# A mixture-of-experts trunk: two of three token groups of an expert on 64 stationary columns

### Which function is being tuned?

```python
def moe_swiglu(x, w_router, b_router, w1, w3, w2):
    t = x.reshape(b * s, d)                       # 256 x 1024
    logits = jnp.dot(t, w_router) + b_router
    top_val, top_idx = lax.top_k(logits, TOP_K)   # 2 of 8
    top_w = jax.nn.softmax(top_val, axis=-1)
    gates = jnp.sum(jax.nn.one_hot(top_idx, N_EXPERTS) * top_w[..., None], axis=1)
    out = jnp.zeros_like(t)
    for e in range(N_EXPERTS):
        he = jax.nn.silu(t @ w1[e]) * (t @ w3[e])           # 1024 -> 3584
        out = out + gates[:, e:e + 1] * (he @ w2[e])        # 3584 -> 1024
    return out
```

### What does the change do?

`wide_of(n)` becomes `wide_groups(n)`, how many of an expert's groups go the wide way: none in the first, two in all others. In the third, fifth and seventh expert (n = 2, 4, 6) the first two groups so have 64 stationary columns, in `up` and in the PAIR block of `down`; the third group keeps its four narrow tiles. Within each row block of `up`, two wide groups are followed by the narrow third; in each strip of `down`, three wide rows by three narrow, one by one, three by three. `pick` takes a first partition and a range of slots, so that 9 picks on 32 or 64 columns replace 12 on 32. The code behind the conditional takes the wide form too; it does not run.

```diff
--- before.py
+++ after.py
@@ -541,9 +541,11 @@
 
         WIDE, WIDE_COLS = 2 * STRIP, PART // 2
 
-        def wide_of(n):
-
-            return groups_of(n) == 2
+        WIDE_GROUPS = 2
+
+        def wide_groups(n):
+
+            return 0 if isinstance(n, int) and n == 0 else WIDE_GROUPS
 
         def wide_sums(g):
 
@@ -1341,18 +1343,20 @@
                     else:
                         gate = sorted_gates[:, :, SORTED_AT[e], :] if number else gates[:, :, 0, :]
 
-                    def pick(j, g, at):
+                    def pick(first, slots, at):
+
                         for i in range(TT):
-                            ins = pe.matmul(ps[j * STRIP:(j + 1) * STRIP, 7, at:at + 2], sel[:, c, i, g * STRIP:(g + 1) * STRIP],
-                                            gate[:, i, :], start=i == 0, stop=i == TT - 1, tile_position=(0, j * STRIP))
+                            ins = pe.matmul(ps[first:first + len(slots), 7, at:at + 2], sel[:, c, i, slots[0]:slots[-1] + 1],
+                                            gate[:, i, :], start=i == 0, stop=i == TT - 1, tile_position=(0, first))
                         return ins
 
+                    pick(0, range(STRIP), SEQ + 4)
+                    pick(STRIP, range(STRIP), SEQ + 4)
+                    pick(P // 2, range(STRIP, CAP), SEQ + 4)
+                    for h in range(2):
+                        pick(h * P // 2, range(2 * STRIP), SEQ + 2 * PAIR)
                     for j in range(STRIPS):
-                        pick(j, max(j - 1, 0), SEQ + 4)
-                    for j in range(STRIPS):
-                        pick(j, j % 2, SEQ + 2 * PAIR)
-                    for j in range(STRIPS):
-                        pick(j, 2, SEQ + 2 * THIRD).then_inc(slots_picked, 1)
+                        pick(j * STRIP, range(2 * STRIP, CAP), SEQ + 2 * THIRD).then_inc(slots_picked, 1)
 
                 def turn_in(number):
 
@@ -1373,13 +1377,13 @@
                                 pe.wait_ge((in_act, in_dve)[g], held(pe, n + 1))
                             if first_unit == M_W3 and k == 0:
                                 pe.wait_ge(silu_ready, g_base + (g + 1))
-                            if wide_of(n):
+                            if g < wide_groups(n):
                                 for b in range(2):
                                     for s in range(2):
                                         ins = pe.matmul(ps[s * WIDE:(s + 1) * WIDE, 2 * g + b, 0:WIDE_COLS], in_x[:, k, 0:WIDE],
                                                         ring_cols(first_unit + k, (2 * s + g) * PART + b * WIDE_COLS, WIDE_COLS),
                                                         start=k == 0, stop=k == KD - 1, tile_position=(0, s * WIDE))
-                                        if g or k == KD - 1:
+                                        if g == many - 1 or k == KD - 1:
                                             ins.then_inc(strip_used[2 * b + s], 1)
                                 continue
                             for b, (at, wide) in enumerate(PIECES):
@@ -1470,6 +1474,14 @@
                                          start=strip == 0 and r == 0, stop=strip == STRIPS - 1 and r == RUN - 1,
                                          tile_position=(0, j * STRIP))
 
+                    def third_rows(rows, strip, u, done_after):
+
+                        for r in rows:
+                            for j in range(STRIPS):
+                                ins = block_product(THIRD, r, strip, j, u + (r > MID_ROW - j // 2))
+                                if r == rows[-1] and j in done_after:
+                                    ins.then_inc(strip_used[j], 1)
+
                     def after_strip(strip):
 
                         if strip == 0 and static and 0 < n < E - 1:
@@ -1485,14 +1497,14 @@
 
                         for h in range(2):
                             u = M_W2 + 2 * strip + (r > MID_ROW - h)
-                            marked = r == RUN - 1 or r == MID_ROW - h
+                            marked = many == WIDE_GROUPS and (r == RUN - 1 or r == MID_ROW - h)
                             a = strip % 2 * PART + r * P + strip // 2 * WIDE
                             c0 = r * D + h * HALF_COLS - (u - M_W2) % 2 * HALF_RUN
                             wide = HALF_COLS // 2 if marked else HALF_COLS
                             for i, at in enumerate(range(0, HALF_COLS, wide)):
                                 ins = pe.matmul(ps[h * WIDE:(h + 1) * WIDE, out_bank(n, PAIR), at:at + wide], hT[:, a:a + WIDE],
                                                 ring_cols(u, c0 + at, wide), start=strip == 0 and r == 0 and at == 0,
-                                                stop=strip == STRIPS - 1 and r == RUN - 1 and at > 0, tile_position=(0, h * WIDE))
+                                                stop=strip == STRIPS - 1 and r == RUN - 1 and at + wide == HALF_COLS, tile_position=(0, h * WIDE))
                                 if marked:
                                     ins.then_inc(strip_used[2 * h + i], 1)
 
@@ -1503,15 +1515,24 @@
                     for strip in range(STRIPS):
                         u = M_W2 + 2 * strip
                         landed(u)
-                        if wide_of(n):
+                        if wide_groups(n):
+                            thirds = many - WIDE_GROUPS
                             pe.wait_ge(hT_ready, g_base + 2)
                             for r in range(MID_ROW):
                                 wide_row(r, strip)
+                            if thirds:
+                                pe.wait_ge(hT_ready, g_base + 3)
+                                third_rows(range(0, MID_ROW), strip, u, range(STRIPS // 2, STRIPS))
                             landed(u + 1)
-                            for r in range(MID_ROW, RUN):
-                                if n == E - 1 and strip == STRIPS - 1 and r > MID_ROW + 1:
+                            if thirds:
+                                wide_row(MID_ROW, strip)
+                                third_rows(range(MID_ROW, MID_ROW + 1), strip, u, range(0, STRIPS // 2))
+                            for r in range(MID_ROW + thirds, RUN):
+                                if static and n == E - 1 and strip == STRIPS - 1 and r > MID_ROW + 1:
                                     pe.wait_ge(last_landed[r - MID_ROW - 2], 16)
                                 wide_row(r, strip)
+                            if thirds:
+                                third_rows(range(MID_ROW + 1, RUN), strip, u, range(STRIPS))
                             after_strip(strip)
                             continue
                         for block in range(blocks_of(n)):
@@ -2578,7 +2599,7 @@
                 def mult(g):
                     strips_past(dve, u_base + (past(M_W3 + KD - 2, many) + g + 1))
                     dve.wait_ge(silu_ready, g_base + (g + 1))
-                    h, sums = (wide_rows(g), wide_sums(g)) if wide_of(n) else (e_h[:, g * PART:(g + 1) * PART], group_sums(g))
+                    h, sums = (wide_rows(g), wide_sums(g)) if g < wide_groups(n) else (e_h[:, g * PART:(g + 1) * PART], group_sums(g))
                     dve.tensor_tensor(h, h, sums, ALU.mult).then_inc(h_ready, 1)
 
                 if not static:
```

### What did one profiled run look like?

One profiled execution on the slowest core, in us unless ns is written; L12 is line 12 of the kernel. 1 busy time (PEld: TensorE's weight loads), 2 busy tenths in 40 slices (PEclk: granted clock), 3 DMA queues, 4 the chain that ended last, 5 costly groups with the idle time before them and its releaser, 6 DMA issues.

```text
span 1200.8 us, 21122 instructions
## 1 busy us (share of the span) xinstructions
PE 1171.2 (98%) x9420; PEld 679.8 (57%) x9421; DVE 348.9 (29%) x605; ACT 262.8 (22%) x396; POOL 58.6 (5%) x114
## 2 busy tenths in 40 slices
PE   8999999999999999999999999999999799999998
PEld 8888888888997444434434434544443353444334
DVE  6977876666995101001001000100100010010000
ACT  5785344344781010000000000000000000000000
POOL 5401300000001000000000000000000000000000
PEclk9999999999999999999999999999999899999999
DMA  7559665564149999999999999999999999999995
GB/s 245 184 171 316 212 200 184 187 199 141 43 178 422 428 423 391 387 425 429 433 425 423 431 430 427 427 428 428 424 432 425 432 427 429 431 423 429 424 426 240
DMA packets 66351, 419.06 MB, mean 349 GB/s; under 512 B 4627, under 2 KB 39056, under 8 KB 50385
## 3 DMA queue, kind: packets, MB, share of 16 engines
q1 hardware_dynamic: 64240, 414.21, 84.9%
q0 software_dynamic: 2016, 3.46, 0.8%
HBM read 417.45 MB, written 2.10 MB: 349 GB/s over the span
## 4 chain that ended last, share of the span: by engine, by line
PE 87%; DMA 7%; ACT 2%; DVE 2%; issue 1%; POOL 0%; SPq 0%; DVEq 0%; ACTq 0%
PE ps L1387 23%; PE ps L1379 14%; PE ps L1469 12%; PE ps L1116 7%; DMA w_pair<-in_moe_w_dram 7%; PE ps L1493 7%; PE ps L833 5%; PE ps L835 5%; PE ps L834 5%; PE ps L1121 3%; PE ps L1415 1%; ACT expert_h L1954 1%; PE ps L1402 1%; PE ps L1361 1%; PE ps L1425 0%
## 5 line engine op out<-in xcount | busy, mean ns | idle before, releaser
L1387 PE MATMUL ps<-w_pair,expert_in 128*32 128x384 f32 (+1 forms) x2688 | 255.7, 539 | 3.9 <-DMA w_pair<-in_moe_w_dram 2.7
L1387 PEld LDWEIGHTS ps<-w_pair,expert_in 128*32 128x32 f32 x2688 | 100.1, 110 | 153.9 <-issue 147.0
L1379 PE MATMUL ps<-w_pair,expert_in 128*64 128x448 f32 x896 | 175.1, 547 | 4.6 <-DMA w_pair<-in_moe_w_dram 4.6
L1998 DVE TENSOR_TENSOR w_lo<-w_raw,w_hi 128x2048 fp32r<-128x2048 f32 (+2 forms) x63 | 127.5, 2050 | 35.7 <-ACT w_hi L1569 35.6
L1379 PEld LDWEIGHTS ps<-w_pair,expert_in 128*64 128x64 f32 x896 | 63.5, 138 | 111.0 <-issue 104.8
L1116 PE MATMUL ps<-act_both,w_hi 128*128 128x512 f32 x352 | 122.5, 396 | 0.0
L1469 PE MATMUL ps<-w_pair,expert_h 128*32 128x512 f32 (+1 forms) x1344 | 109.8, 486 | 0.9 <-ACT expert_h L1954 0.9
L1569 ACT ACTIVATE w_hi<-w_raw 128x2048 fp32r<-128x2048 f32 (+2 forms) x62 | 104.4, 1718 | 4.4 <-DMA w_raw<-in_mla_w_kvb_dram 2.4
L2582 DVE TENSOR_TENSOR expert_h<-expert_h,ps 128x896 f32<-128x896 f32 x20 | 21.8, 1088 | 275.1 <-PE ps L1379 140.1
L1121 PE MATMUL ps<-act_both,w_lo 128*128 128x256 f32 x352 | 91.3, 280 | 0.0
L1469 PEld LDWEIGHTS ps<-w_pair,expert_h 128*32 128x32 f32 x1344 | 47.5, 110 | 63.0 <-issue 51.8
(11 more groups left out here) (403 smaller groups left out, 1404.9 us busy)
## 6 DMA issues: line engine op xcount, KB each, us to landing
w_pair<-in_moe_w_dram SPq DMA_DIRECT2D x59, 3584.0 KB, 34.4
w_pair<-in_moe_w_dram SPq DMA_DIRECT2D x42, 1792.0 KB, 12.5
w_raw<-in_ffn_w_dram SPq DMA_DIRECT2D x33, 1024.0 KB, 5.5
w_ring<-in_moe_w_dram SPq DMA_DIRECT2D x16, 1792.0 KB
w_raw<-in_lru_w_in_dram SPq DMA_DIRECT2D x8, 1024.0 KB, 5.5
w_ring_low<-in_moe_w_dram SPq DMA_DIRECT2D x8, 896.0 KB
w_ring_high<-in_moe_w_dram SPq DMA_DIRECT2D x8, 896.0 KB
w_ring_high<-in_moe_w_dram SPq DMA_DIRECT2D x7, 1024.0 KB
```

Source lines behind the costliest of these rows:

```text
L1379: ins = pe.matmul(ps[s * WIDE:(s + 1) * WIDE, 2 * g + b, 0:WIDE_COLS], in_x[:, k, 0:WIDE], ring_cols(first_unit + k, (2 * s + g) * PART + ...
L1387: ins = pe.matmul(ps[j * STRIP:(j + 1) * STRIP, 2 * g + b, 0:wide], in_x[:, k, g * STRIP:(g + 1) * STRIP], ring_cols(first_unit + k, j * P ...
L1998: dve.tensor_tensor(w_lo[s][:, 0:w], raw[s][:, 0:w], w_hi[h][:, 0:w].bitcast(F32), ALU.subtract).then_inc(lo_ready, 1)
```

### How fast was the old version?

| what | us |
|---|---|
| median of 3 runs | 1204.32 (1202.08 to 1204.84) |
| span of the profiled execution | 1200.8 |
| TensorE busy | 1171.2 (98%) |
| VectorE, ScalarE, GpSimd busy | 348.9, 262.8, 58.6 |
| instructions, all engines | 21122 |
| mean granted TensorE clock | 0.997 |

### Faster or slower?

Change in run time: +0.91%.

The changed kernel takes 1214.38 us (median; 1214.22 to 1214.69), the kernel before beside it 1203.2 us (1201.1 to 1204.84). The ratio is 1.0091, 95% interval 1.0079 to 1.0103: slower by 0.9%, 11.2 us.

A forecast was written before the change was run, and what follows sets the result against it. TensorE was taken to lag the loads in three-group experts and overtake them in two-group ones, starving 11.9 us. Switches add 23.8, pauses absorb 11.9: span 1200.8 to 1212.7, plus 3.5 to the median, 1216.3 us (1211 to 1223).

The forecast's parts named there:

- the 3.5 us added to the span: Whole program: the median of the runs, 1204.3, lies 3.5 us above the profiled span; the same distance was assumed after.
- The products themselves, 0: `up` and `down`: narrow and wide products take the same time a group, and fewer instructions save nothing visible; 0 us.
- The price of a switch, 0.16 and 0.12 us: TensorE: going from 32 to 64 stationary columns costs 0.16 us, from 64 to 32 0.12 us.
- The sum 7.4 us an expert: Each changed expert: 25 more switches to 64 columns and 28 more to 32, 4.0 + 3.4 us on TensorE.
- The picks, 0 beside their switches: Picks: between 1.2 us saved by fewer records and 1.6 us lost to longer chains along a tile; taken as 0.
- Sum 23.8 us on TensorE: All eight experts: 12.8 + 10.7 us for added switches, and 0.3 for nine that now lead from 128 columns to 64.
- The pauses take 11.9 of it: Fourth, sixth and seventh expert: TensorE's starvation of 11.9 us is filled by the added work, leaving +11.9 us.
- One reading: Kernel before, after 1000.01 us: nothing waits for a load any more.
- The estimate of the lead: Loads ahead of TensorE: 28.7 us at 501.84, with the change never 0, so all three pauses go; good to some 5 us.
- rival of free switches: Switches between two column tilings cost nothing in mid-stream, TensorE starves as before: 1204.3, or 1203.1 us at best; chance 0.04.
- that of paying instructions: Changed experts: 368 fewer records each save up to 0.01 us apiece, 3.7 us reaching the end, 1200.6 us; chance 0.02.
- that of pauses that stay: Ends of two-group experts: loads stall on a full ring and pauses return; 1228.1 us if all, 1220 with a third; chance 0.10.

The follow-up runs named there:

- old picks: The changed kernel with the 12 picks on 32 columns of the kernel before: 1212.19 us, ratio to the kernel before 1.0090.
- Third only: Kernel before, with two groups on 64 columns in the third expert too, the fifth and seventh staying narrow, picks of before: 1202.0 us, ratio 0.9998.
- seventh only: Kernel before, with two groups on 64 columns in the seventh expert too, the third and fifth staying narrow, picks of before: 1209.66 us, ratio 1.0058.
- just-filled: Against the kernel before: third expert wide in `up` and `down`, fifth in `up` alone, seventh narrow, picks of before: 1201.99 us, ratio 0.9994.
- wide in `up` alone: The changed kernel with `down` of the third, fifth and seventh expert narrow as before: 1207.11 us, ratio to the kernel before 1.0035.
- fewer-switches run: The changed kernel with the narrow group first in `up`'s second, fourth and sixth row block of third, fifth and seventh expert: 1211.16 us, ratio 1.0068.
- all-narrow: The kernel before with no wide products in any expert: 1205.1 us, ratio 1.0024.
- new picks alone: The kernel before with only the new `pick` and its calls in place of its own: 1204.39 us, ratio 1.0011.
- third and fifth: Against the kernel before: third and fifth expert wide in `up` and `down`, seventh narrow, picks of before: 1205.09 us, ratio 1.0022.

### Why was the prediction right?

It gave 1216.3 us (1211 to 1223) and +11.9 us; measured were 1214.38 and +11.2. The profiled execution has a span of 1212.9 us, where 1212.7 was forecast. The 1.9 us by which the absolute value is too high are in the 3.5 us added to the span: every run whose span is on record is only 1.7 to 1.9 us longer than it. By that the profiled execution of the kernel before, 1200.8 us, is a run of some 1202.6, which is where its medians in the experiments lie (1202.55 to 1202.87, 16 to 21 runs each), and 1204.3, the median of three runs, was too high a start.

- *The products themselves, 0.* Holds. With old picks the wide two-group expert and, fully narrow, the same expert differ by 0.3 to 0.5 us, which are switches at its borders; 336 more records in the eighth expert cost nothing.
- *The price of a switch, 0.16 and 0.12 us.* Holds: 0.28 us in a row block (a changed `up` takes 8 x 4.80 = 38.4 us a pass, as forecast), 0.26 a pair in a strip, 0.29 a pair where they were taken away. The sum 7.4 us an expert is 123.07 - 115.58 = 7.5, of which 0.14 moved over from the expert before it (82.16 to 82.02).
- *The picks, 0 beside their switches.* Mis-sized, at the upper bound given: 0.43 us a pick in an expert of two groups and 0.37 in a changed one, of which the switches are 0.28. The other 0.09 to 0.15 are close to the 0.2 given there for the chain along a tile (four picks instead of three), which no run isolates; the smaller number of calls saves nothing that shows.
- *Sum 23.8 us on TensorE.* 0.8 in the first expert, 3 x 0.29 and 3 x 7.86 make 25.3; about 1 of the 1.5 us over it is the picks.
- *The pauses take 11.9 of it.* Holds, and was the step at which most could have gone wrong: without it the forecast would have been twice the measured loss. Third only, seventh only and just-filled show it from three sides. One reading was off without harm: TensorE does wait for a load once more after 1000.01, 0.15 us before 1009.39. The estimate of the lead (28.7 us at the second expert's start, 7.4 to 8.2 left at the ends) was some 3 us too high where a run tests it, wide in `up` alone: it left 1.3 us there, and TensorE waited 1.6. That is within the 5 us said, and in the changed kernel, where it left 7.4 us at the least, it did no harm.
- 25.3 - 12.0 is 13.3, and the span rose by 12.1: in the profile after, the first expert begins at 386.60 us instead of 387.80. That start varies from 386.6 to 388.3 over the profiled executions of all these kernels. That the span came out within 0.2 us is so in part luck: 1.5 us more on TensorE and 1.2 us at this start nearly cancel.

The rival of free switches is excluded by the fewer-switches run, that of paying instructions by the all-narrow one, that of pauses that stay by the windows after. What the Trainium skill says of mode switches (TensorEngine Tiling (Array Packing), Key Properties), that changing the tiling mode drains TensorE, agrees with the 0.26 to 0.29 us a pair found here.

### What carries over to other kernels?

Two forms of the same product that run equally fast apart may not be interleaved for nothing: on TensorE here every change between 32 and 64 stationary columns cost 0.12 to 0.16 us, so group by form, or do not mix. And where an engine overtakes its loads and stops now and then, ask of each microsecond whether it lies ahead of or behind the last stop: ahead it was free up to the sum of the pauses, behind it counted in full, and so the same edit was worth 0 in the third expert and 7 us in the seventh.

### What was not expected of the hardware?

After a pause for a load TensorE's clock may drop, and this is part of the time. Windows of 5 us around the last pause, all products narrow (the seventh column is the granted clock):

```profile
1000.00:1005.00 5.00, 4.29 (x28) 1.28 (x32) 0.00 (x0) 0.00 (x0) 0.00 (x0) 0.66 0.97 419
1005.00:1010.00 5.00, 5.00 (x60) 1.74 (x56) 0.00 (x0) 0.00 (x0) 0.00 (x0) 1.00 1.04 447
```

and the same stretch of the kernel before:

```profile
1000.00:1005.00 5.00, 4.99 (x56) 1.74 (x60) 0.00 (x0) 0.00 (x0) 0.00 (x0) 1.00 0.92 396
```

0.66 over 5 us is 3.4 us at 1.2 GHz instead of 2.4, 1.7 us of work lost. TensorE had paused just before in both (3.17 us, and 2.58 in the kernel before); in the one execution the clock fell, in the other not. It fell also with the new picks alone (a pause of 2.22 us), in the third-only (2.72) and in the seventh-only kernel (2.07), each at 0.99 for the seventh expert, and not behind the 1.64 us of the wide-in-`up` kernel. So the length of the pause does not decide it.

What it costs is in the chain between the end of the pause and the pick of the seventh expert. The kernel before, whose chain starts again at a second short wait there, third only and all narrow:

```profile
1009.39 18.23 PE ps L1387 x190
1027.62 0.57 PE ps L1346 x42
...
997.60 28.95 PE ps L1389 x286
1026.54 0.54 PE ps L1348 x41
...
1000.72 28.95 PE ps L1387 x286
1029.66 0.54 PE ps L1346 x41
```

With the low clock it is 28.95 us (so also with the new picks alone), without it 1027.62 - 1000.01 = 27.61: 1.3 us, less than 1.7, since the kernel before waits 0.15 us for the next load at 1009.39 and so uses part of the time. Of the 1.9 us by which the all-narrow kernel's seventh expert exceeds its pause in the kernel before (5.1 and 3.2), 1.3 are this and 0.6 the longer wait (3.17 and 2.58).

A second thing varies. The last long wait ends when a load lands, and that landing came 496.95 us after the start of the second expert with the third alone changed, 498.17 in the kernel before, 498.69 with the seventh alone and 499.59 all narrow. Of the 2.5 us that the all-narrow windows leave open, 1.4 are this later landing and 1.2 lie behind it. Why the landing moves, no run isolates.

How much of either is in the runs is open. In favour of the clock: over 58 runs of the kernel before, the 16 with a mean granted clock of 0.993 to 0.995 average 1203.6 us, the 15 with 0.998 only 1202.1, though the two groups overlap (1202.4 to 1205.1 and 1200.5 to 1203.9); with the third alone changed the two runs with 0.996 and 0.997 take 1205.3 us, the nine others 1200.9 to 1202.3. Against it as the whole account: the mean does not tell a fall behind the last pause from one ahead of it; third and fifth spread over 2.65 us without a pause and at 0.999 to 1.000; and the just-filled kernel gained 0.9 us inside its interval. That the low clock costs 1.3 us in the executions that have it is shown; that it is why the all-narrow kernel and the new picks alone came out slower than expected is likely in part, not shown.
